# Weights of a two-layer decoder step stored in DRAM in blocks, with 4 KB pieces per partition instead of 1 KB

## Chip, cores and metric

The kernel runs on one core of a Trainium2 chip. The metric is the device time of one execution in microseconds.

## The reference

One inference step of a two-layer hybrid decoder on 288 tokens (256 prompt tokens and 8 sequences of 4 new ones), all in float32. Four weight matrices per layer carry nearly all of the arithmetic.

```python
D_MODEL = 2048; SEQ = 256; DEPTH = 2; DEC_BATCH = 8; DEC_SEQ = 4; D_FF = 5632

# per layer, for prompt and samples alike
xn = _rmsnorm(h, norm_mix[l])
h_in = jnp.einsum('btd,dc->btc', xn, w_in)          # 2048 -> 5632 columns
q_s, k_s, v_s, q_r, k_r, v_r, g_r = jnp.split(h_in, SPLITS, axis=-1)
# sliding-window attention with sinks and a relative bias || gated retention
x = x + jnp.einsum('btc,cd->btd', cat, w_o)         # 2048 -> 2048

def _ffn(x, g, w_gate_up, w_down):
    xn = _rmsnorm(x, g)
    a, b = jnp.split(jnp.einsum('btd,df->btf', xn, w_gate_up), 2, axis=-1)
    return x + jnp.einsum('btf,fd->btd', jax.nn.silu(a) * b, w_down)
```

## The kernel before

All weights are streamed once through four buffers `raw`, each 128 partitions by 4 row tiles by 256 columns (512 KB). SyncE issues one DMA per chunk when the chunk that lay in the buffer has been split. ScalarE rounds half a chunk to `w_hi` (fp32r), VectorE subtracts to get `w_lo`, and TensorE does three matmuls for each 128x128 tile and 288 tokens: hi with hi, lo of x with hi, and hi of x with lo. `w_hi` and `w_lo` are rings of four half chunks, so TensorE's progress frees them, then ScalarE's and VectorE's progress frees `raw`, and that lets SyncE issue. GpSimd's own queue loads the attention caches and the retention state and, at the start, writes a 1.5 MB table `bias_rows` to DRAM and copies the old cache windows from DRAM to DRAM; ScalarE's queue loads three quarters of x and the constant tables.

Of the kernel before, what the change touches and what calls it, by code (L numbers as in the profile page):

```python
# [32 lines left out]
P = 128  # L33
D_MODEL = 2048
DEPTH = 2
# [5 lines left out]
KT = D_MODEL // P  # L41
D_FF = 5632
FT = D_FF // P
# [7 lines left out]
PAIR = 2 * P  # L51
# [4 lines left out]
R_IN, R_O, R_FFN, R_DOWN = 0, 22, 30, 74  # L56
# [3 lines left out]
FULL = (4, 4, 4, 4)  # L60
# [49 lines left out]
def hybrid_trunk(nc, xT, cache_k, cache_v, state, rel_bias, w_in, sinks, sinksT, w_o, gainsT, w_gate_up,  # L110
# [3 lines left out]
    with ExitStack() as ctx:  # L114
        def sb(name, shape, dt=F32):
            return ctx.enter_context(nc.sbuf_tensor(name, shape, dt))

        def sem(name):
            return ctx.enter_context(nc.semaphore(name))
# [8 lines left out]
        cst = sb("cst", [P, TABLE_COLS])  # L128
        gains = sb("gains", [P, 2 * DEPTH + 1, KT])
# [92 lines left out]
        raw_loaded = [sem(f"raw_loaded{s}") for s in range(4)]  # L222
# [84 lines left out]
        block = ctx.enter_context(nc.Block())  # L307

        def load_x(e, i):
            e.dma_start(x_res[:, 4 * i:4 * i + 4, :],  # L310
                        xT.rearrange("(t p) n -> p t n", p=P)[:, 4 * i:4 * i + 4, :]).then_inc(x_loaded[i], 16)


        @block.sync
        def _(sp):
            sp.dma_start(gains[:], gainsT).then_inc(gains_loaded, 16)
            load_x(sp, 0)

            def load_round(r, w, layer, col, kt0=0, sizes=FULL, chunks=4):
                view = w.rearrange("l (t p) n -> p l t n", p=P)  # L320
                kt = kt0
                for s in range(chunks):

                    j = 2 * s + 1
                    sp.wait_ge(split_ready[j % 4], 2 * r + j // 4 + 1)
                    src = view[:, bass.ds(layer, 1), kt:kt + sizes[s], bass.ds(col, PAIR)]
                    sp.dma_start(raw[s][:, 0:sizes[s], :],
                                 src.rearrange("p l t n -> p (l t) n")).then_inc(raw_loaded[s], 16)
                    kt += sizes[s]

            with sp.Fori(0, DEPTH) as layer:
                r0 = layer * ROUNDS
                for n, col in enumerate((IN_K, IN_V)):
                    load_round(r0 + n, w_in, layer, col)
                with sp.Fori(0, 4) as i:
                    load_round(r0 + 2 + i, w_in, layer, i * PAIR)
                with sp.Fori(0, RH) as g:
                    for n, col in enumerate((IN_QR, IN_KR, IN_VR, IN_GR)):
                        load_round(r0 + 6 + g * 4 + n, w_in, layer, g * PAIR + col)
                with sp.Fori(0, 8) as i:  # L340
                    load_round(r0 + R_O + i, w_o, layer, i * PAIR)
                with sp.Fori(0, FT // 2) as i:
                    load_round(r0 + R_FFN + i * 2, w_gate_up, layer, i * PAIR)
                    load_round(r0 + R_FFN + i * 2 + 1, w_gate_up, layer, i * PAIR + D_FF)
                with sp.Fori(0, 8) as i:
                    for n, sizes in enumerate(DOWN_ROUNDS):
                        load_round(r0 + R_DOWN + i * 3 + n, w_down, layer, i * PAIR, 16 * n, sizes)

            load_round(DEPTH * ROUNDS, w_in, 0, 0, chunks=2)

# [1130 lines left out]
    return cst, hot  # L1481


# [30 lines left out]
```

## Time and profile before

| what | value |
|---|---|
| time, median of 3 runs | 2715.16 us (2713.46 to 2715.79) |
| the profiled execution's own time | 2715.43 us, span 2713.9 us |
| TensorE matmul (PE) busy | 2632.7 us, 97% |
| VectorE, ScalarE, GpSimd busy | 1503.6 (55%), 1248.3 (46%), 175.1 (6%) us |
| ScalarE idle before `w_hi` (L360), of it ended by TensorE | 1127.6, 1089.4 us |
| DMA packets | 425971, 414989 of them under 2 KB; 458.96 MB |
| SyncE's queue (q1) | 404.38 MB, 48.4% of 16 engines' span |
| issue to landing, median: w_gate_up, w_in, w_down, w_o | 3.6, 3.6, 3.7, 4.2 us |
| issue to landing at the start: store of bias_rows | 33.5 us |
| the same, cache copies new_ks, new_vs | 9.6, 15.0 us |

PE is TensorE, DVE VectorE, ACT ScalarE, POOL GpSimd and SP SyncE. A busy PE is modelled and need not be PE at its peak. The granted clock is given as a share of full speed. Idle time is put down to what released the engine.

### The profile page before, as it was taken

The numbers are of one execution on the slowest core, as the hardware profiler recorded it, in microseconds if no ns is written. First come the engines' busy times: TensorE is split into PE (matmuls) and PEld (weight loads), VectorE is DVE, ScalarE is ACT, GpSimd is POOL, SyncE is SP. The second block draws the span as 40 slices with busy tenths as digits, with TensorE's granted clock in tenths as the row PEclk, the third lists the DMA queues.
The fourth block names the chain that finished last, engine by engine and source line by source line (L and its number), as shares of the span: only waits on it lengthen the run. The fifth ranks groups of instructions, "written<-read, shape, count | busy, mean of one in ns | idle before, by whom it ended". The sixth has DMA issues, their size and how long they took to land.

```text
span 2713.9 us, 53788 instructions
## 1 busy us (share of the span) xinstructions
PE 2632.7 (97%) x19722; PEld 2598.8 (96%) x19722; DVE 1503.6 (55%) x2387; ACT 1248.3 (46%) x2237; POOL 175.1 (6%) x219
## 2 busy tenths in 40 slices
PE   5899999999999999999999999999999999999997
PEld 4899999999999999999999999999999999999996
DVE  5456666655555555445455666666555555544545
ACT  3355555544444444444444555544444444444443
POOL 3400001100000000000010000010000000000000
PEclk9899999999999999999999999999999999999998
DMA  6845556555555555554556556555555555555554
GB/s 160 259 133 193 195 184 190 155 170 162 168 164 161 168 166 159 160 157 156 162 158 191 194 192 197 159 168 161 168 165 160 168 166 158 169 162 155 156 161 136
DMA packets 425971, 458.96 MB, mean 169 GB/s; under 512 B 16317, under 2 KB 414989, under 8 KB 425840
## 3 DMA queue, kind: packets, MB, share of 16 engines
q1 hardware_dynamic: 407488, 404.38, 48.4%
q0 software_dynamic: 14432, 48.36, 5.6%
q10 hardware_dynamic: 3984, 5.34, 0.6%
q8 instruction: 41, 0.67, 0.1%
q14 instruction: 26, 0.21, 0.0%
HBM read 434.54 MB, written 27.53 MB: 170 GB/s over the span
## 4 chain that ended last, share of the span: by engine, by line
PE 62%; issue 31%; DMA 2%; DVE 2%; DVEq 1%; ACT 1%; POOLq 1%; ACTq 0%; SPq 0%
PE ps L976 19%; PE ps L978 19%; PE ps L980 19%; DMA raw<-w_in 2%; DVE w_lo L646 1%; PE ps L1217 1%; PE ps L1226 1%; PE ps L1154 1%; DVE xg_lo L658 0%; PE ps L1175 0%; PE ps L993 0%; PE ps L1141 0%; PE ps L1205 0%; DVEq L906 0%; ACT w_hi L360 0%
## 5 line engine op out<-in xcount | busy, mean ns | idle before, releaser
L646 DVE TENSOR_TENSOR w_lo<-raw,w_hi 128x512 fp32r<-128x512 f32 x1572 | 1077.5, 695 | 924.7 <-ACT w_hi L360 908.6
L360 ACT ACTIVATE w_hi<-raw 128x512 fp32r<-128x512 f32 x1572 | 959.9, 620 | 1127.6 <-PE ps L980 1089.4
L976 PE MATMUL ps<-xg_hi,w_hi 128*128 128x288 f32 x4224 | 1267.4, 300 | 39.6 <-DVE w_lo L646 35.4
L980 PE MATMUL ps<-xg_hi,w_lo 128*128 128x288 f32 x4224 | 1248.8, 296 | 0.0
L978 PE MATMUL ps<-xg_lo,w_hi 128*128 128x288 f32 x4224 | 1248.3, 296 | 0.0
L976 PEld LDWEIGHTS ps<-xg_hi,w_hi 128*128 128x128 f32 x4224 | 797.7, 189 | 46.4 <-DVE w_lo L646 34.3
L978 PEld LDWEIGHTS ps<-xg_lo,w_hi 128*128 128x128 f32 x4224 | 797.0, 189 | 0.5
L980 PEld LDWEIGHTS ps<-xg_hi,w_lo 128*128 128x128 f32 x4224 | 797.1, 189 | 0.0
L976 PE MATMUL ps<-cat_hi,w_hi 128*128 128x288 f32 x1024 | 303.6, 296 | 15.4 <-DVE w_lo L646 15.4
L980 PE MATMUL ps<-cat_hi,w_lo 128*128 128x288 f32 x1024 | 303.2, 296 | 0.0
L978 PE MATMUL ps<-cat_lo,w_hi 128*128 128x288 f32 x1024 | 303.0, 296 | 0.0
L980 PE MATMUL ps<-hid_hi,w_lo 128*128 128x288 f32 x896 | 265.0, 296 | 0.0
L978 PE MATMUL ps<-hid_lo,w_hi 128*128 128x288 f32 x896 | 264.9, 296 | 0.0
L976 PE MATMUL ps<-hid_hi,w_hi 128*128 128x288 f32 x896 | 264.7, 295 | 0.0
L976 PEld LDWEIGHTS ps<-cat_hi,w_hi 128*128 128x128 f32 x1024 | 192.4, 188 | 18.4 <-issue 18.3
L978 PEld LDWEIGHTS ps<-cat_lo,w_hi 128*128 128x128 f32 x1024 | 192.8, 188 | 0.1
L980 PEld LDWEIGHTS ps<-cat_hi,w_lo 128*128 128x128 f32 x1024 | 192.2, 188 | 0.0
L978 PEld LDWEIGHTS ps<-hid_lo,w_hi 128*128 128x128 f32 x896 | 168.5, 188 | 0.0
L976 PEld LDWEIGHTS ps<-hid_hi,w_hi 128*128 128x128 f32 x896 | 168.3, 188 | 0.0
L980 PEld LDWEIGHTS ps<-hid_hi,w_lo 128*128 128x128 f32 x896 | 168.2, 188 | 0.0
L1300 POOL TENSOR_TENSOR sq_acc<-sq_acc,pair_tmp 128x288 f32<-128x288 f32 x32 | 27.2, 849 | 1813.0 <-ACT pair_tmp L380 1813.0
L658 DVE SCALAR_TENSOR_TENSOR xg_lo<-x_res,gains,xg_hi (+1 forms) x80 | 63.3, 835 | 62.4 <-ACT xg_hi L372 62.4
(200 smaller groups left out, 1242.4 us busy)
## 6 DMA issues: line engine op xcount, KB each, us to landing
raw<-w_gate_up SPq DMA_DIRECT2D x352, 512.0 KB, 3.6
raw<-w_in SPq DMA_DIRECT2D x178, 512.0 KB, 3.6
raw<-w_down SPq DMA_DIRECT2D x160, 512.0 KB, 3.7
raw<-w_o SPq DMA_DIRECT2D x64, 512.0 KB, 4.2
st<-state POOLq DMA_DIRECT2D x16, 1024.0 KB, 7.7
new_rs<-st POOLq DMA_DIRECT2D x16, 1024.0 KB, 5.9
raw<-w_down SPq DMA_DIRECT2D x32, 256.0 KB, 2.9
yT<-x_res ACTq DMA_DIRECT2D x4, 576.0 KB, 3.1
```

Of the source, the lines that this page charges most:

```text
L360: nc.scalar.activation(w_hi[q][:, 0:n, :], raw[s][:, n * (j % 2):n * (j % 2) + n, :], ACT.Copy).then_inc(hi_ready[q], 1)
L646: nc.vector.tensor_tensor(w_lo[q][:, 0:n, :], raw[s][:, n * (j % 2):n * (j % 2) + n, :], w_hi[q][:, 0:n, :].bitcast(F32), ALU.subtract).th ...
L658: ins = nc.vector.scalar_tensor_tensor(xg_lo[:, bass.ds(t + c, 1), :], x_res[:, bass.ds(t + c, 1), :], gains[:, norm, bass.ds(t + c, 1)], ...
L976: nc.tensor.matmul(out, w_hi[q][:, t, cols], x_hi[:, x, :], start=(k == 0), stop=False, skip_group_check=True)
L978: nc.tensor.matmul(out, w_hi[q][:, t, cols], x_lo[:, x, :], start=False, stop=False, skip_group_check=True)
L980: ins = nc.tensor.matmul(out, w_lo[q][:, t, cols], x_hi[:, x, :], start=False, stop=(k == kts - 1), skip_group_check=True)
L1154: ins = nc.tensor.matmul(bank("state_q", PAIR, NS, 0, NS * j), q_own[:, d, NS * b:NS * b + NS], st[:, 2 * b + d, :], start=(h + d == 0), s ...
L1217: ins = nc.tensor.matmul(bank("ret_st", PAIR, P, PAIR * d), kr_tok[:, b, P * d:P * d + P], vr_tok[:, b, :], start=(b == 0), stop=(b == 1))
L1226: ins = nc.tensor.matmul(bank(f"st{b}", PAIR, P, PAIR * d), k_own[:, b % OWN, P * d:P * d + P], v_stack[:], start=True, stop=True)
L1300: nc.gpsimd.tensor_tensor(sq_acc[:], sq_acc[:], pair_tmp[:, 0, :], ALU.add)
```

## The change

The host program stores each weight matrix as blocks of 512 rows by 256 columns, and within a block partition by partition: for each of 128 partitions, 4 row tiles of 256 columns lie together. The DMA of a chunk then takes 4 KB in one piece for each partition (2 KB for the chunks of two row tiles at the end of `w_down`), where it took 1 KB for each row. The values that reach `raw`, the order of the DMAs, their waits and all compute instructions are as before. The rearrangement on the host is outside the device time.

```diff
-            def load_round(r, w, layer, col, kt0=0, sizes=FULL, chunks=4):
-                view = w.rearrange("l (t p) n -> p l t n", p=P)
+            def load_round(r, w, layer, n, kt0=0, sizes=FULL, chunks=4):
                 kt = kt0
                 for s in range(chunks):
 
                     j = 2 * s + 1
                     sp.wait_ge(split_ready[j % 4], 2 * r + j // 4 + 1)
-                    src = view[:, bass.ds(layer, 1), kt:kt + sizes[s], bass.ds(col, PAIR)]
+                    block, t = kt // 4, kt % 4
+                    src = w[bass.ds(layer, 1), bass.ds(n, 1), block:block + 1, :, t:t + sizes[s], :]
                     sp.dma_start(raw[s][:, 0:sizes[s], :],
-                                 src.rearrange("p l t n -> p (l t) n")).then_inc(raw_loaded[s], 16)
+                                 src.rearrange("l n b p t c -> p (l n b t) c")).then_inc(raw_loaded[s], 16)
                     kt += sizes[s]
...
-                    load_round(r0 + n, w_in, layer, col)
+                    load_round(r0 + n, w_in, layer, col // PAIR)
...
+def blocked(w):
+
+    import numpy as np
+
+    depth, rows, cols = w.shape
+    return np.asarray(w).reshape(depth, rows // 512, 4, P, cols // PAIR, PAIR).transpose(0, 4, 1, 3, 2, 5)
...
-        "w_in": w_in, "sinks": sinks, "sinksT": np.asarray(sinks).T, "w_o": w_o,
-        "gainsT": gains.reshape(2 * DEPTH + 1, KT, P).transpose(2, 0, 1), "w_gate_up": w_gate_up,
-        "w_down": w_down, "tables": cst, "onehot": hot,
+        "w_in": blocked(w_in), "sinks": sinks, "sinksT": np.asarray(sinks).T, "w_o": blocked(w_o),
+        "gainsT": gains.reshape(2 * DEPTH + 1, KT, P).transpose(2, 0, 1), "w_gate_up": blocked(w_gate_up),
+        "w_down": blocked(w_down), "tables": cst, "onehot": hot,
```

## Rows read from the trace of the kernel before

**Rows 1.** Waits from 0 to 140 us: total us, times, longest us.

```profile
PE ps L976 <- DVE w_lo L646: 33.8, 4, 19.0
...
ACT w_hi L360 <- DMA raw<-w_in: 33.8, 5, 22.5
```

**Rows 2.** The chain that ended last, 30 to 140 us: start us, us, what.

```profile
39.55 32.45 DMA raw<-w_in
...
93.62 17.03 DMA raw<-w_in
```

**Rows 3.** Busy time by stretch, all engines, in the start.

```profile
35.00:80.00 45.00, 26.03 (x183) 25.66 (x182) 15.76 (x21) 11.36 (x20) 11.40 (x17) 0.77 0.61 120
80.00:100.00 20.00, 20.00 (x153) 19.95 (x152) 10.51 (x15) 8.15 (x14) 17.13 (x32) 1.00 0.88 276
100.00:120.00 20.00, 15.85 (x99) 15.62 (x99) 6.04 (x10) 4.89 (x9) 7.69 (x13) 0.83 0.90 270
```

The columns are the stretch, its length, the busy us and instructions of PE, PEld, DVE, ACT and POOL, the granted PE clock, the busy share of the 16 DMA engines and GB/s.

More of the change, by code:

```diff
@@ L333, in _ @@
                 for n, col in enumerate((IN_K, IN_V)):
-                    load_round(r0 + n, w_in, layer, col)
+                    load_round(r0 + n, w_in, layer, col // PAIR)
                 with sp.Fori(0, 4) as i:
-                    load_round(r0 + 2 + i, w_in, layer, i * PAIR)
+                    load_round(r0 + 2 + i, w_in, layer, i)
                 with sp.Fori(0, RH) as g:
                     for n, col in enumerate((IN_QR, IN_KR, IN_VR, IN_GR)):
-                        load_round(r0 + 6 + g * 4 + n, w_in, layer, g * PAIR + col)
+                        load_round(r0 + 6 + g * 4 + n, w_in, layer, g + col // PAIR)
                 with sp.Fori(0, 8) as i:
-                    load_round(r0 + R_O + i, w_o, layer, i * PAIR)
+                    load_round(r0 + R_O + i, w_o, layer, i)
                 with sp.Fori(0, FT // 2) as i:
-                    load_round(r0 + R_FFN + i * 2, w_gate_up, layer, i * PAIR)
-                    load_round(r0 + R_FFN + i * 2 + 1, w_gate_up, layer, i * PAIR + D_FF)
+                    load_round(r0 + R_FFN + i * 2, w_gate_up, layer, i)
+                    load_round(r0 + R_FFN + i * 2 + 1, w_gate_up, layer, i + FT // 2)
                 with sp.Fori(0, 8) as i:
                     for n, sizes in enumerate(DOWN_ROUNDS):
-                        load_round(r0 + R_DOWN + i * 3 + n, w_down, layer, i * PAIR, 16 * n, sizes)
+                        load_round(r0 + R_DOWN + i * 3 + n, w_down, layer, i, 16 * n, sizes)
             load_round(DEPTH * ROUNDS, w_in, 0, 0, chunks=2)
```

## The prediction

> Outside the start the kernel is bound by TensorE. It is 97% busy, and ScalarE, which takes each weight chunk first, waits far longer for TensorE to free the ring (1089.4 us) than for the chunk to land: its waits for `raw` are 33.8 us, all in the first 140 us, and they come out again as four waits of TensorE for the split, 33.8 us, the longest 19.0 [rows 1]. Shorter loads can therefore gain nothing after that stage; the matmuls themselves are untouched.
>
> In the start the chain goes through two slow loads, 32.45 and 17.03 us for 512 KB [rows 2], where the median over the kernel is 3.6 us. The first runs beside the 33.5 us store of `bias_rows`, the second beside the copies of the caches. What it costs: in the undisturbed 20 us from 80 on TensorE does 153 matmuls, 7.65 per us. From 35 to 80 it did 183, worth 23.9 us, so 21.1 us were lost, part in idling and part at a granted clock of 0.77; from 100 to 120 it did 99, worth 12.9, and lost 7.1 us [rows 3]. Together 28.2 us is the most that can come back there.
>
> My estimate is that the DMA engines serve the queues in turn, piece by piece. A chunk then needs a quarter as many turns, and the 32.45 us load would be near 8 us, ahead of the time TensorE runs dry. The load beside the cache copies gains less, since the DMA engines are 88 to 90% busy there [rows 3]. I take three quarters of the 28.2 us as returned, 21 us: 2715 - 21 = 2694 us. The remainder is cold clock and a wait that moves elsewhere.
>
> The strongest way to a slower kernel is that the bigger weight pieces crowd out the loads of x, which the first products need too: the first matmuls would start up to 10 us later, and with the store's slow engines still holding the chunks back the time would be near 2723 us.
>
> I predict 2694 us, 8 times in 10 between 2683 and 2711, with chances of 0.82 faster, 0.12 within 0.2%, and 0.06 slower.

## The result: 10 us less, all of it from the first 136 us

The changed kernel took 2704.45 us (median of 6 runs, 2701.72 to 2706.11), the kernel before on the same chip 2714.31 us (2712.03 to 2716.37): ratio 0.9962, with an interval of [0.9949, 0.9975], or 9.9 us less. I had forecast 21 us less.

The page of the changed kernel: span 2703.2 us, 10.7 less than before. TensorE's busy time is the same (2632.7 us before), so its idle time fell from 81.2 to 70.2 us. The weight queue's share of the DMA engines hardly moved (48.4% before), although it has less than a third of the packets.

```profile
span 2703.2 us, 53788 instructions
...
PE 2633.0 (97%) x19722; PEld 2598.6 (96%) x19722; DVE 1502.7 (56%) x2387; ACT 1248.0 (46%) x2237; POOL 175.5 (6%) x219
...
DMA packets 132339, 458.96 MB, mean 170 GB/s; under 512 B 16317, under 2 KB 20749, under 8 KB 132208
...
q1 hardware_dynamic: 113856, 404.38, 47.8%
...
raw<-w_gate_up SPq DMA_DIRECT2D x352, 512.0 KB, 3.5
raw<-w_in SPq DMA_DIRECT2D x178, 512.0 KB, 3.6
raw<-w_down SPq DMA_DIRECT2D x160, 512.0 KB, 3.6
```

In the steady state a chunk lands in the same 3.5 to 3.6 us, and TensorE did not wait for it before either. The waits from 0 to 140 us, against [rows 1]:

```profile
ACT w_hi L360 <- DMA raw<-w_in: 28.6, 5, 14.0
...
PE ps L976 <- DVE w_lo L646: 22.7, 6, 9.4
```

TensorE's waits fell from 33.8 to 22.7 us, 11.1 us, close to the 10.7 us between the spans. From 140 us on they are alike in both traces (17.0 us each). The chain still goes through two slow loads in the same places as in [rows 2], now of 24.88 and 15.44 us instead of 32.45 and 17.03:

```profile
46.76 24.88 DMA raw<-w_in
...
94.09 15.44 DMA raw<-w_in
```

And the stretches of [rows 3] with the one ahead of them, in the same columns; the first line is the kernel before, from 22 to 35 us, the others are the changed kernel:

```profile
22.00:35.00 13.00, 11.47 (x66) 11.50 (x67) 12.97 (x21) 4.78 (x7) 4.58 (x3) 1.00 0.40 122
...
22.00:35.00 13.00, 12.11 (x74) 11.91 (x75) 12.19 (x20) 3.66 (x6) 5.45 (x2) 0.81 0.48 150
35.00:80.00 45.00, 34.86 (x244) 34.18 (x243) 19.77 (x26) 14.98 (x26) 10.74 (x17) 0.89 0.66 145
80.00:100.00 20.00, 20.00 (x152) 20.00 (x152) 9.46 (x14) 8.03 (x13) 17.00 (x31) 1.00 0.75 250
100.00:120.00 20.00, 17.36 (x120) 17.12 (x119) 7.86 (x12) 6.09 (x10) 8.08 (x14) 0.91 0.89 301
```

From 35 to 80 us TensorE was busy for 34.86 us instead of 26.03: 8.8 us of idle time are gone where the store of `bias_rows` runs. From 100 to 120 us it is 1.5 us (17.36 against 15.85), beside the cache copies. The 22 to 35 us stretch gave 0.6 us (12.11 against 11.47).

### The profile page after: what moved, and what is told of

The parts are those of the page before. It is cut to its first block, busy times and chain, and to the rows that moved or that the text cites. A ratio compares the mean times of both kernels' runs of the same rounds, so it can differ in the third digit from the quotient of the medians.

```text
span 2703.2 us, 53788 instructions
## 1 busy us (share of the span) xinstructions
PE 2633.0 (97%) x19722; PEld 2598.6 (96%) x19722; DVE 1502.7 (56%) x2387; ACT 1248.0 (46%) x2237; POOL 175.5 (6%) x219
## 4 chain that ended last, share of the span: by engine, by line
PE 62%; issue 31%; DVE 2%; DMA 2%; DVEq 1%; ACT 1%; POOLq 1%; ACTq 0%; SPq 0%
PE ps L976 19%; PE ps L978 19%; PE ps L980 19%; DMA raw<-w_in 2%; DVE w_lo L646 1%; DVE xg_lo L658 1%; PE ps L1217 1%; PE ps L1226 1%; PE ps L1154 1%; PE ps L1175 0%; PE ps L993 0%; PE ps L1141 0%; PE ps L1205 0%; DVEq L906 0%; ACT w_hi L360 0%
```

## What the two traces say of the two queues

The DMA view of the kernel before from 53.5 to 67.5 us, in the middle of the store (q0 is GpSimd's queue with the store, q1 the weights; records, MB, share of 16 engines):

```profile
DMA packets 305, 0.86 MB, mean 61 GB/s; under 512 B 0, under 2 KB 153, under 8 KB 305
...
q0 software_dynamic: 152, 0.70, 47.1%
q1 hardware_dynamic: 153, 0.16, 3.1%
```

The same view of the changed kernel from 60 to 67.5 us:

```profile
q0 software_dynamic: 80, 0.37, 40.2%
q1 hardware_dynamic: 80, 0.29, 9.6%
```

Two things are to be read here. The store occupies about half of the engines: 47.1% of 16 is 7.5, and 8 of its 16 shares are complete at once while the other 8 take until its end. And in these two windows the queues advance one record for one record, 152 to 153 and 80 to 80, whatever the size of the weight piece. A record of the store is 0.70 MB / 152 = 4.6 KB, three rows of the table. A turn on one of the eight engines lasts 14 x 8 / 152 = 0.74 us before and 7.5 x 8 / 80 = 0.75 us after. Each engine holds a sixteenth of a chunk, which is 32 pieces of 1 KB or 8 of 4 KB, so a chunk needs 23.6 us on the slow engines, those that hold the store, before, and 6.0 us after, for as long as turns are taken.

They are not taken all the time. In the changed kernel the view from 46 to 58 us, and those from 50 to 52 and from 55 to 57 us, which have no line of the weight queue at all, are:

```profile
DMA packets 290, 1.20 MB, mean 100 GB/s; under 512 B 16, under 2 KB 16, under 8 KB 289
...
q0 software_dynamic: 131, 0.60, 47.4%
q1 hardware_dynamic: 158, 0.58, 19.2%
```

```profile
q0 software_dynamic: 21, 0.10, 45.5%
```

```profile
q0 software_dynamic: 22, 0.10, 47.6%
```

Of the 158 records 16 are the small ones that end a share, 128 are the halves of two chunks on the free engines, and the last 14 belong to the time from 57 us on. So from 46 to 57 us the store had all the turns on its engines, while weight pieces waited there; the turns one for one begin near 57 us. With 1 KB pieces they begin near 52 us, by the counts in stretches of 1 us; from 46.5 to 48 us the store had 17 records there and the weights none. Both times SyncE's issue of a further chunk had been held up ahead of it: from 53.2 us for 3.9 us after, and from 50.5 us for 16.3 us before (the median is 0.33 and 0.37 us):

```profile
50.52 16.31 SPq L327 DMA_DIRECT2D raw<-w_in  x1
```

The held issue is not what that chunk waited for: its shares on the free engines landed by 70.0 us, its others by 76.1 us, behind three chunks that had been issued ahead of it. Whether the full queue starts the turns is not shown.

The store's destination has 8 heads as its slowest dimension. The Trainium skill, "DMA: Bandwidth & Descriptors", section "Why a DMA increments its semaphore by 16 and not by 1", says that a transfer is spread over the largest number of engines up to 16 that divides the slowest dimension of both sides; that would be 8, and the 47.1% agrees.

## Experiments

### w_in_blocked_only: only the weights loaded in the start have 4 KB pieces

```diff
+                    if w is w_in:
                         block, t = kt // 4, kt % 4
...
+                    else:
+                        view = w.rearrange("l (t p) n -> p l t n", p=P)
+                        src = view[:, bass.ds(layer, 1), kt:kt + sizes[s], bass.ds(n * PAIR, PAIR)]
```

> Only w_in is stored in blocks (4 KB pieces); w_o, w_gate_up and w_down are read in 1 KB pieces as before. Theory 1 (the gain comes from the first 140 us, where only w_in is loaded, beside the store of bias_rows and the copies of the caches): the whole gain stays, 2704 us, within 3. Rival (loads of bigger pieces give a little everywhere): w_in has 178 of the 786 chunk loads, so about a quarter of the 10 us, near 2712 us.

Measured: 2704.15 us against 2714.93, ratio 0.9964 [0.9951, 0.9976]. The whole gain is there although 608 of 786 chunks are read in 1 KB pieces. Bigger pieces give nothing after the start, where the queue is mostly alone and TensorE is the limit.

### before_no_store and after_no_store: the store of bias_rows left out

```diff
-            pool.dma_start(bass.AP(bias_rows, 0, [[P * XLEN, HEADS], [XLEN, P], [1, XLEN]]),
-                           setup_rows[:, 0:XLEN].unsqueeze(1).to_broadcast([HEADS, P, XLEN])
-                           ).then_inc(rows_stored, 16)
-            pool.wait_ge(rows_stored, 16)
...
+        "bias_rows": np.zeros((HEADS, P, XLEN), np.float32),
```

> 1 KB pieces as before; the store of the bias_rows table is left out (the attention bias is read from a table of zeros given as an input), so no outputs of attention are right but all other work is the same. Theory 1 (in the stretch from 35 to 80 us the store holds half of the DMA engines and the weight chunks wait for it; 183 matmuls where 344 fit, 21 us lost): 2714 - 19 = 2695 us, between 2692 and 2698. Rival (the lost time is due to 1 KB pieces as such, or to the start of x and the clock, and the store only happens to run beside): at most 5 us gained, 2709 or more.

> 4 KB pieces, and the store of bias_rows left out in the same way. Theory 1 (4 KB pieces gain by sharing the slow engines with the store): without the store the two layouts differ only by what the copies of the caches and the first loads give, 2 to 4 us, so 2691 to 2694 us. Rival (4 KB pieces gain by themselves): the gap of 10 us to the 1 KB layout stays, 2685 us.

Measured: 2702.95 us with 1 KB pieces (ratio 0.9957 [0.9941, 0.9974]) and 2696.73 us with 4 KB pieces (0.9935 [0.9919, 0.9952]), against 2714.93. The store costs 12.0 us with 1 KB pieces and, from the 2704.45 of the changed kernel, 7.7 us with 4 KB pieces. The gap of the layouts falls from 9.9 to 6.2 us. That is neither the 2 to 4 us of my theory nor the unchanged 10 of the rival, and both times lie above the ranges that I had expected (2692 to 2698 and 2691 to 2694 us).

The trace of the 1 KB kernel without the store, by waits from 0 to 140 us, by stretch, and in the chain:

```profile
PE ps L975 <- DVE w_lo L645: 16.5, 4, 5.8
```

```profile
35.00:80.00 45.00, 42.14 (x318) 41.72 (x316) 22.74 (x30) 17.10 (x28) 31.50 (x54) 1.00 0.74 229
80.00:100.00 20.00, 17.67 (x113) 17.67 (x114) 9.55 (x14) 7.61 (x13) 4.00 (x5) 0.83 0.95 322
```

```profile
63.37 17.45 DMA raw<-w_in
```

The stretch from 35 to 80 us is nearly whole (42.14 us busy, 26.03 with the store), which confirms that the store was what held it back. TensorE's waits in the start fall by 33.8 - 16.5 = 17.3 us, near the 19 expected. But in the attention stages of the two layers TensorE then waits longer: from 340 to 680 us and from 1700 to 2040 us 2.4 and 2.5 us, where it was 0.8 in each, so 3.3 us are lost again, and with 4 KB pieces the same (2.6 and 2.4 us). I did not find out why; the attention's bias is zeros here and GpSimd is 31 us ahead. The load beside the cache copies is slow here too, 17.45 us. With 4 KB pieces that load took less:

```profile
62.34 14.27 DMA raw<-w_in
...
PE ps L975 <- DVE w_lo L645: 11.4, 3, 5.8
...
80.00:100.00 20.00, 20.00 (x146) 20.00 (x146) 9.40 (x15) 7.60 (x12) 3.99 (x5) 0.95 0.88 317
```

So a part of the gain does not need the store: 16.5 - 11.4 = 5.1 us of waits. The largest piece of it is behind the copies, from 80 to 100 us (20.00 us busy against 17.67). But leaving the store out also moves the copies, which are issued at 60.9 us instead of 92.2, and in its presence the layouts differed by 1.5 us beside them. These two runs therefore do not tell exactly how much of the 9.9 us the store alone makes.

### pieces_2k: 2 KB pieces

```diff
-                    block, t = kt // 4, kt % 4
-                    src = w[bass.ds(layer, 1), bass.ds(n, 1), block:block + 1, :, t:t + sizes[s], :]
+                    src = w[bass.ds(layer, 1), bass.ds(n, 1), kt // 2:(kt + sizes[s]) // 2, :, :, :]
...
-    return np.asarray(w).reshape(depth, rows // 512, 4, P, cols // PAIR, PAIR).transpose(0, 4, 1, 3, 2, 5)
+    return np.asarray(w).reshape(depth, rows // 256, 2, P, cols // PAIR, PAIR).transpose(0, 4, 1, 3, 2, 5)
```

> All weights in blocks of 256 rows, so that a chunk has 2 KB pieces, two for each partition; store and all else as in the changed kernel. If an engine that is busy with the store takes one weight piece for each of its pieces (about 0.7 us), a chunk needs 16 turns there, 12 us, against 32 turns (23 us) and 8 turns (6 us): the time lies between the two layouts, 2707 to 2711 us. If only the bytes on the engines counted, pieces of 2 KB would give nothing, 2714; if only the number of descriptors in the queue had blocked the issue, they would give nearly all, 2704 to 2705.

Measured: 2707.35 us, ratio 0.9976 [0.9966, 0.9985], between the layouts as expected of turns, and above the 2704 to 2705 us expected if a held issue had been the cause, although SyncE's longest issue fell from 16.3 to 2.7 us. The waits from 0 to 140 us, the chain, and the queues from 60 to 67.5 us:

```profile
PE ps L975 <- DVE w_lo L645: 26.5, 4, 13.7
```

```profile
41.24 27.89 DMA raw<-w_in
```

```profile
q0 software_dynamic: 83, 0.38, 45.1%
q1 hardware_dynamic: 82, 0.16, 5.7%
```

TensorE's waits go 33.8, 26.5, 22.7 us for pieces of 1, 2 and 4 KB, and the turn is again one for one (83 to 82, 7.5 x 8 / 83 = 0.72 us).

### before_store_512 and after_store_512: the store cut in three by columns

```diff
-            pool.dma_start(bass.AP(bias_rows, 0, [[P * XLEN, HEADS], [XLEN, P], [1, XLEN]]),
-                           setup_rows[:, 0:XLEN].unsqueeze(1).to_broadcast([HEADS, P, XLEN])
-                           ).then_inc(rows_stored, 16)
-            pool.wait_ge(rows_stored, 16)
+            for c in range(3):
+                pool.dma_start(bass.AP(bias_rows, c * P, [[P * XLEN, HEADS], [XLEN, P], [1, P]]),
+                               setup_rows[:, c * P:c * P + P].unsqueeze(1).to_broadcast([HEADS, P, P])
+                               ).then_inc(rows_stored, 16)
+            pool.wait_ge(rows_stored, 48)
```

> Weights in 1 KB pieces as before; the store of bias_rows writes the same 1.5 MB with the same 8 source rows, but as three DMAs of one third of the columns each, so that its pieces are 512 bytes. If a DMA engine takes the two queues in turn, piece by piece, the price of a turn falls from 0.7 us to at most a quarter, a chunk of 32 turns lands in about 8 us where it took 25 to 32, and most of the 17 us that leaving the store out took from TensorE's waits come back: 2698 to 2704 us. Rival (the engines are held for the store's bytes or until its end, whatever the pieces): no gain, 2714 us, or slower if small pieces make the store longer than 34 us.

> Weights in 4 KB pieces as changed, and the store in 512 byte pieces in the same way. Turns theory: the wait behind the store goes altogether, about as with the store left out: 2694 to 2699 us, and the gap between the two weight layouts falls from 10 us to 3 to 6. Rival (held for the store's bytes): 2704 us, as with the large pieces.

Measured: 2720.04 us with 1 KB pieces (ratio 1.0028 [1.0018, 1.0038]) and 2709.66 us with 4 KB pieces (0.9984 [0.9974, 0.9994]), against 2713.34. Both got slower, by 6.7 us and, against the 2704.45 us measured at another time, by 5.2 us (by the two ratios to the kernel before, 0.9984 and 0.9962, it is 6.0), where I had expected both faster. The edit did not do what I meant. The queues of the 1 KB kernel from 46 to 61 us:

```profile
q0 software_dynamic: 221, 0.82, 90.0%
q1 hardware_dynamic: 138, 0.13, 2.8%
```

The store's records are 0.82 MB / 221 = 3.7 KB on average, so the 512-byte pieces were not served one by one. They now keep nearly all 16 engines busy, and each takes on average 15 x 16 x 0.9 / 221 = 0.98 us instead of 0.74. So this does not test a smaller turn; it shows a dearer one on more engines. Both layouts lose about as much, and the gap between them stays, at 10.4 us. The same page and section of the Trainium skill says that a transfer of this queue with fewer than 16 engines starts on the next ones by a cursor; three transfers of 8 would then cover all 16, and the 90.0% agrees.

## Why the prediction was right in its direction and place, and off by half in its size

**Main cause.** At the start GpSimd's queue writes a 1.5 MB table to DRAM for 34 us, and this store occupies 7.5 of the 16 DMA engines. Every weight chunk has a sixteenth on each engine and is complete only when the slowest is done. There, once turns were taken, the two queues were served record by record (152 to 153 in 14 us), at 0.74 us for a turn that is nearly all store. Pieces of 4 KB in place of 1 KB cut a chunk's turns from 32 to 8, and by the landing times three chunks that met the store were complete by 72 us (at 45.4, 64.9 and 71.6), where one had been (at 72.0): two chunks ahead, which TensorE needs 6.2 us for. TensorE's idle time from 35 to 80 us fell by 8.8 us of the 10.7 us by which the spans differ, and the kernel went from 2714.31 to 2704.45 us. With only `w_in`, the weights of the start, in 4 KB pieces it took 2704.15 us: nothing is gained elsewhere. With the store left out the layouts differ by 6.2 us instead of 9.9; the cache copies then run 31 us earlier, so the share of the store alone in the 9.9 us is known only from the trace, by the 8.8 us.

**Where the kernel is bound: right.** The forecast was that TensorE sets the time after the first 140 us and nothing can be gained there. TensorE's busy time is 2632.7 and 2633.0 us, and its waits after 140 us are the same in both traces.

**Turns between the queues, piece by piece: right once they began.** It was called an estimate. The counts show it (152 to 153 from 53.5 to 67.5 us before, 80 to 80 from 60 to 67.5 us after), and with pieces of 2 KB the kernel took 2707.35 us, between the two. Ahead of that, from 46 to 57 us in the changed kernel, the weights got no turn at all, as is said below. The Trainium skill, "DMA: Bandwidth & Descriptors", section "Queues, rings and completion order", has the engines go round the queues too, but by whole packets of some 9 to 17 descriptors. In this trace the weight queue gave one 1 KB or one 4 KB record in each turn, so for it the turn was shorter than the page has it; the measurement decides.

**"The 32.45 us load would be near 8 us, ahead of the time TensorE runs dry": wrong, and this is the step that failed.** The slowest load still took 24.88 us. Two things were missing. First, the turns are not taken from the beginning. From 46 to 58 us the store had 131 records served and the weights 158, of which 16 were the small records that end a share and 128, by the landing times, the halves of two chunks on the eight engines without the store; from 50 to 52 and from 55 to 57 us the weights had none, and the turns on the slow engines, those with the store, began near 57 us. A chunk issued at 41.35 us, with its half on the engines without the store complete at 45.2 us, landed at 64.9 us, and ScalarE waited 14.0 us for it. At 6.0 us for a chunk it would by my estimate have landed before 52 us, about when ScalarE ran dry (50.9 us). Why the weights are passed over at first stays open. Second, the forecast divided the time of one load by four and did not ask for the rate of supply. TensorE uses a chunk of 24 matmuls in 24 / 7.65 = 3.1 us (153 matmuls in 20 us). At 8 turns of 0.75 us the slow engines supply one in 6.0 us, half of what is needed: the next chunk came 6.7 us behind the one at 64.9 us.

**"Three quarters of the 28.2 us lost from 35 to 80 and from 100 to 120 us come back": the mis-sized term.** The stretch beside the store gave 8.8 us of idle time and the one beside the cache copies 1.5 us. The copies cost nearly as much with either layout: the load beside them fell only from 17.03 to 15.44 us. Even with the store left out altogether and 4 KB pieces the kernel took 2696.73 us, 18.2 us less than the 2714.93 us measured beside it for the kernel before, so 21 us was more than the layout and the store's removal reach together.

**The way to a slower kernel, in which the bigger weight pieces delay the loads of x: did not come.** The x loads on ScalarE's queue did take longer, 12.7 us against 9.6, but TensorE did 74 matmuls from 22 to 35 us, where it had done 66.

**What was tried and did not decide.** With the store cut into three transfers by columns the kernel took 2720.04 us with 1 KB and 2709.66 us with 4 KB weight pieces. That was meant to make a turn cheap, and made it dearer (0.98 us) and spread it over all the engines. The two layouts stayed 10.4 us apart. A cheaper turn was therefore never measured, and the part that the store's own piece size plays is not shown.

## What to carry to other kernels

Here a larger piece gained where two queues met on the same DMA engines: while they took turns, a transfer paid for each of its pieces one turn of the other queue. Where the queue was mostly alone and the compute engine was the limit, 1 KB and 4 KB pieces gave the same time. To size such a gain, compare the supply under contention (turns per chunk times the turn) with the rate of use for as long as the other transfer lasts, look at how many engines that transfer sits on, and count the records of both queues in short stretches, since here no turn was given at all for 11 us of the store.

## What the runs showed of the hardware that I had not expected

- A store with 8 as its slowest dimension kept about 7.5 of 16 DMA engines busy for 34 us. In the kernel before the longest weight load was complete on eight shares 27 us ahead of the other eight, by the landing times.
- Two copies from DRAM to DRAM of 1984 KB each, issued one behind the other and 9.6 and 15.0 us long, slowed a load beside them nearly alike with all three piece sizes: 17.03 us with 1 KB pieces, 15.68 us with 2 KB, 15.44 us with 4 KB, where 3.6 us is the median.

```profile
94.36 15.68 DMA raw<-w_in
```

- With 4 KB pieces no weight piece passed from 46 to 57 us on the engines that the store held, though pieces waited there, and then the two queues took turns one for one. With 1 KB pieces the turns began near 52 us. In both cases SyncE's issue of a further chunk had been held up from shortly before, for 3.9 and 16.3 us in all.
- A store of 1536-byte rows was served in records of 0.70 MB / 152 = 4.6 KB, three rows each. Three stores of 512 KB with rows of 512 bytes were served in records of 3.7 KB on average, each 0.98 us, and kept 90.0% of the 16 engines' time from 46 to 61 us.
